# Half of a gate projection moved from the recurrence into the prompt attention

**Profile.** The page is one execution under the profiler, slowest core; times in us unless marked ns, Lnnn a source line. Parts: engine busy times, 40 slices in busy tenths (PEclk is TensorE's granted clock), DMA queues, the critical chain, the costliest instruction groups (busy, mean ns, idle before and its releaser), DMA issues. The chain is left out here.

```text
span 2918.2 us, 61299 instructions
## 1 busy us (share of the span) xinstructions
PE 2554.3 (88%) x23034; PEld 2264.0 (78%) x23034; DVE 1476.4 (51%) x2685; ACT 1013.3 (35%) x1985; POOL 491.6 (17%) x649
## 2 busy tenths in 40 slices
PE   6897875766789879999999798989999899999899
PEld 4895662333479857777777698979999899999898
DVE  4553432534435346666665454356666433666632
ACT  3333322323333333333333333234444332444332
POOL 0000006554200034444434100000000000000000
PEclk9996556767789979999999899989999999999999
DMA  4840006575465223233323564334444444444443
GB/s 167 269 120 11 0 28 226 197 234 192 162 200 151 74 57 76 71 75 76 76 73 76 176 197 134 120 108 147 150 147 146 131 150 139 147 151 146 127 156 109
DMA packets 369858, 378.70 MB, mean 130 GB/s; under 512 B 37626, under 2 KB 329549, under 8 KB 368409
## 3 DMA queue, kind: packets, MB, share of 16 engines
q1 hardware_dynamic: 363956, 358.77, 40.3%
q0 software_dynamic: 1296, 13.11, 1.2%
q10 hardware_dynamic: 4438, 4.40, 0.6%
HBM read 356.53 MB, written 27.94 MB: 132 GB/s over the span
## 5 line engine op out<-in xcount | busy, mean ns | idle before, releaser
L228 DVE TENSOR_TENSOR ffn_lo<-ffn_raw,ffn_hi 128x1024 fp32r<-128x1024 f32 x264 | 319.5, 1223 | 366.9 <-ACT ffn_hi L224 366.7
L224 ACT CAST ffn_hi<-ffn_raw 128x1024 fp32r<-128x1024 f32 x264 | 275.6, 1048 | 558.1 <-PE banks L340 522.1
L340 PE MATMUL banks<-n_hi,ffn_hi 128*128 128x320 f32 x1408 | 437.9, 311 | 15.8 <-DVE ffn_lo L228 15.8
L340 PE MATMUL banks<-n_lo_ffn,ffn_hi 128*128 128x320 f32 x1408 | 436.8, 310 | 0.0
L340 PE MATMUL banks<-n_hi,ffn_lo 128*128 128x320 f32 x1408 | 436.6, 310 | 0.0
L340 PEld LDWEIGHTS banks<-n_hi,ffn_hi 128*128 128x128 f32 x1408 | 265.9, 189 | 17.2 <-issue 17.0
L340 PEld LDWEIGHTS banks<-n_lo_ffn,ffn_hi 128*128 128x128 f32 x1408 | 265.9, 189 | 0.0
L340 PEld LDWEIGHTS banks<-n_hi,ffn_lo 128*128 128x128 f32 x1408 | 265.8, 189 | 0.0
L340 PE MATMUL banks<-g_hi,ffn_hi 128*128 128x320 f32 x704 | 219.9, 312 | 13.5 <-DVE ffn_lo L228 13.5
L2117 POOL TENSOR_TENSOR gate_low<-work,gate_high 128x512 fp32r<-128x512 f32 x128 | 167.7, 1311 | 339.2 <-ACT gate_high L1998 339.1
L340 PE MATMUL banks<-g_lo,ffn_hi 128*128 128x320 f32 x704 | 218.9, 311 | 0.0
(11 more groups left out here) (437 smaller groups left out, 5768.9 us busy)
## 6 DMA issues: line engine op xcount, KB each, us to landing
ffn_raw<-w_up SPq DMA_DIRECT2D x176, 512.0 KB, 3.5
ffn_raw<-w_down SPq DMA_DIRECT2D x88, 512.0 KB, 3.3
ring_attention<-cache_kv_sel SPq DMA_DIRECT2D x128, 256.0 KB, 3.6
work<-w_in SPq DMA_DIRECT2D x128, 256.0 KB, 2.8
work<-cache_kv_cmp SPq DMA_DIRECT2D x96, 256.0 KB, 3.6
shift_raw<-w_in SPq DMA_DIRECT2D x48, 512.0 KB, 3.6
qkv_raw<-w_in SPq DMA_DIRECT2D x40, 512.0 KB, 4.6
merge_raw<-w_out SPq DMA_DIRECT2D x32, 512.0 KB, 3.4
```

The lines of the kernel that those rows point to most:

```text
L224: self.nc.scalar.copy(self.hi[:, j % 4, :, 0:n], self.raw[:, j % 4, :, 0:n]).then_inc(self.rounded, 1)
L228: self.nc.vector.tensor_tensor(self.lo[:, j % 4, :, 0:n], self.raw[:, j % 4, :, 0:n], self.hi[:, j % 4, :, 0:n].bitcast(F32), ALU.subtract ...
L340: ins = nc.tensor.matmul(out, lhs, rhs, start=first and n == 0, stop=last and n == 2)
```

**Starting point.**

| what | value |
|---|---|
| median of 3 runs | 2923.83 us (2919.3 to 2931.64) |
| profiled execution, its own time | 2920.01 us |
| its span | 2918.2 us |
| TensorE matmul busy | 2554.3 us (88%) |
| VectorE / ScalarE / GpSimd busy | 1476.4 / 1013.3 / 491.6 us |
| DMA | 378.70 MB, mean 130 GB/s |

**Computes.**

```python
p = rms_norm(x, norm_g) @ w_in
p_q, p_cmp, p_sel, p_win, p_gate, p_shift, p_merge = jnp.split(p, _splits(PROJ_SIZES), axis=-1)
...
g_a, g_b = jnp.split(p_merge, 2, axis=-1)          # 2048 columns each
m = jax.nn.sigmoid(g_a) * (o_att @ w_a) + jax.nn.sigmoid(g_b) * (y_rw @ w_b)
h = x + m @ w_o
```

**Change tried.** The gate projection of the first branch (columns 0 to 2047 of `p_merge`, 16 result tiles, 64 granules, 256 products) is made in the prompt attention; the recurrence keeps the second branch (256 products, 32 in a turn instead of 64). The attention's loops over its four turns are unrolled, a copy of the low part of `n` is loaded again into the attention's work area, and the banks of PSUM are shared out anew: banks 2 and 3 hold the gate sums. Each attention turn has 16 granules, at fixed places between its steps.

```diff
+        nLp = overlay("n_lo_prompt", "ring", 6016, [P, KD, NT])
+        early_raw = [ringflat[:, 11136 + 512 * i:11648 + 512 * i].rearrange("p (a b) -> p a b", b=P) for i in range(4)]
+        early_high = [overlay(f"early_high{i}", "ring", 13184 + 512 * i, [P, 4, P]) for i in range(4)]
+        early_low = [overlay(f"early_low{i}", "ring", 15232 + 512 * i, [P, 4, P]) for i in range(4)]
+        early_out = [vo(NT) for _ in range(2)]
+        early_bank = (bank[3], bank[2])
...
+            @block.sync
+            def _(sp):
+                def store_early(t):
+                    sp.wait_ge(early_taken, t + 1)
+                    sp.dma_start(gate_kept[0, t, :, :], early_out[t % 2]).then_inc(early_stored[t % 2], 16)
+                for n in range(4 * TILES):
+                    t, k = n // 4, n % 4 * 4
+                    if n >= 4:
+                        sp.wait_ge(early_used, n - 3)
+                    cols = t // 2 * 256 + t % 2 * P
+                    sp.dma_start(early_raw[n % 4], gate_w[:, k:k + 4, cols:cols + P]).then_inc(early_landed[n % 4], 16)
+                    if n >= 10 and n % 4 == 2:
+                        store_early(n // 4 - 2)
...
+            @block.gpsimd
+            def _(pool):
+                for q in range(4):
+                    pool.dma_start(nLp[:, 4 * q:4 * q + 4, :], low_dram[:, 4 * q:4 * q + 4, :]).then_inc(low_in, 16)
+                for n in range(4 * TILES):
+                    pool.wait_ge(early_rounded, n + 1)
+                    nc.gpsimd.tensor_tensor(early_low[n % 4][:, :, :], early_raw[n % 4], early_high[n % 4][:, :, :].bitcast(F32), ALU.subtract).then_inc(early_cut, 1)
...
+                def granules(h, ns):
+                    for n in ns:
+                        n += 16 * h
+                        pe.wait_ge(early_cut, n + 1)
+                        if n == 0:
+                            pe.wait_ge(low_in, 64)
+                        if n % 4 == 0 and n >= 8:
+                            pe.wait_ge(early_taken, n // 4 - 1)
+                        for kk in range(4):
+                            k = n % 4 * 4 + kk
+                            last = three_passes(early_bank[n // 4 % 2][:, 0:NT], early_high[n % 4][:, kk, :], early_low[n % 4][:, kk, :],
+                                                nH[:, k, :], nLp[:, k, :], True, k == 0, k == KD - 1)
+                        last.then_inc(early_used, 1)
...
-                with pe.Fori(0, HPG) as h:
+                for h in range(HPG):
...
                     scores(0, h)
                     scores(1, h)
+                    granules(h, (0, 1))
...
                     PE.done("ctrans", last)
+                    granules(h, (2, 3))
...
                         if u + 2 < 8:
                             scores(u + 2, h)
+                        granules(h, ((4,), (5,), (6,), (8,), (9,), (11,), (12,), (14,))[u])
                         if u:
                             product(u - 1)
+                        granules(h, ((), (), (7,), (), (10,), (), (13,), ())[u])
                     product(7)
+                    granules(h, (15,))
...
+                def round_early(h, ns):
+                    for n in ns:
+                        n += 16 * h
+                        if n < 4 * TILES:
+                            act.wait_ge(early_landed[n % 4], 16 * (n // 4 + 1))
+                            nc.scalar.copy(early_high[n % 4][:, :, :], early_raw[n % 4]).then_inc(early_rounded, 1)
+                def take_early(t):
+                    act.wait_ge(early_used, 4 * t + 4)
+                    if t >= 2:
+                        act.wait_ge(early_stored[t % 2], 16 * (t // 2))
+                    nc.scalar.copy(early_out[t % 2], early_bank[t % 2][:, 0:NT]).then_inc(early_taken, 1)
...
                         AC.done(f"pt{u}", nc.scalar.copy(PT[:, u % 2, 0:2 * nk], bank[4 + u % 2][:, 0:2 * nk]))
+                        if u in (1, 3, 6):
+                            take_early(4 * h + (1, 3, 6).index(u))
+                        round_early(h, ((6,), (7,), (8,), (9, 10), (11,), (12, 13), (14,), (15, 16))[u])
```

In the recurrence (two of its places; the others change alike):

```diff
                 def turn(p, first, final):
-                    for n in range(16):
+                    for n in range(8):
                         gate_load(p, n)
...
                         PE.done(f"r1_{e}", last)
-                        gate(p, g0 + 4, 2)
+                        gate(p, g0 + 3, 1)
...
                         PE.done(f"rhat{e}", last)
-                        gate(p, g0 + 12, 2)
...
-                        gate(p, g0 + 16, 2)
...
                         PE.done(f"y{e}", last)
-                        gate(p, g0 + 18, 2)
...
-                        gate(p, 40 + (2 * c if c < 8 else c + 8), 2 if c < 8 else 1)
+                        gate(p, 16 + c, 1)
```

More of the change, by code:

```diff
@@ L653, in _layer @@
     attention = ExitStack()
+    placed("ring")
     ringflat = ring_of(attention, "ring_attention")
@@ L773, in prompt_attention @@
         U = range(8)
+        TILES = 16
+        nLp = overlay("n_lo_prompt", "ring", 6016, [P, KD, NT])
+        early_raw = [ringflat[:, 11136 + 512 * i:11648 + 512 * i].rearrange("p (a b) -> p a b", b=P) for i in range(4)]
+        early_high = [overlay(f"early_high{i}", "ring", 13184 + 512 * i, [P, 4, P]) for i in range(4)]
+        early_low = [overlay(f"early_low{i}", "ring", 15232 + 512 * i, [P, 4, P]) for i in range(4)]
+        assert v.at <= 6016 and 15232 + 2048 <= RING
+        vo = Carve(work, att_w)
+        early_out = [vo(NT) for _ in range(2)]
+        gate_w = a["w_in"].rearrange("l (k p) c -> p (l k) c", p=P)[:, :, C_MERGE:]
+        early_landed = [sem(f"eg_landed{i}") for i in range(4)]
+        early_stored = [sem(f"eg_stored{i}") for i in range(2)]
+        early_rounded, early_cut, early_used, early_taken = (sem(f"eg_{n}") for n in ("rounded", "cut", "used", "taken"))
+        low_in = top.enter_context(nc.semaphore("eg_low"))
+        early_bank = (bank[3], bank[2])
         PE = Steps(sem("pa_pe"), ["cmp", "s0", "s1", "ctrans"] + [x for u in U for x in [f"t{u}"] + [f"s{u + 2}"] * (u < 6) + [f"o{u - 1}"] * (u > 0)] + ["o7"])
@@ L784, in prompt_attention @@
         with nc.Block() as block:
+            @block.sync
[11 more added lines that the diff above has]
+                        store_early(n // 4 - 2)
+                for t in (TILES - 2, TILES - 1):
+                    store_early(t)
+                for i in range(2):
+                    sp.wait_ge(early_stored[i], 8 * TILES)
+            @block.gpsimd
[5 more added lines that the diff above has]
+                    nc.gpsimd.tensor_tensor(early_low[n % 4][:, :, :], early_raw[n % 4], early_high[n % 4][:, :, :].bitcast(F32), ALU.subtract).then_inc(early_cut, 1)
             @block.tensor
@@ L803, in _ @@
                         gp, e, qi, hs, nk = unit(u)
-                        last = mm(bank[2 + e][:, u * 4:u * 4 + 4], qs[hs, gp, qi * P:(qi + 1) * P], kcT[hs, gp, 0:NP_BLK], start=True, stop=True)
+                        last = mm((bank[2], bank[6])[e][:, 480 + u * 4:484 + u * 4], qs[hs, gp, qi * P:(qi + 1) * P], kcT[hs, gp, 0:NP_BLK], start=True, stop=True)
                     PE.done("cmp", last)
@@ L848, in _ @@
                     for qi in range(2):
-                        last = nc.tensor.transpose(bank[j % 4][:, qi * P:(qi + 1) * P], orow[:, qi, j * P:(j + 1) * P], ident)
+                        last = nc.tensor.transpose(bank[(0, 1, 4, 5)[j % 4]][:, qi * P:(qi + 1) * P], orow[:, qi, j * P:(j + 1) * P], ident)
                     last.then_inc(turned, 1)
@@ L854, in _ @@
                 AC.start(act)
-                with act.Fori(0, HPG) as h:
+                def round_early(h, ns):
[9 more added lines that the diff above has]
+                    nc.scalar.copy(early_out[t % 2], early_bank[t % 2][:, 0:NT]).then_inc(early_taken, 1)
+                for h in range(HPG):
                     act.wait_ge(PE.sem, PE.before(h))
+                    if h:
+                        take_early(4 * h - 1)
                     for gp in range(2):
-                        AC.done(f"q{gp}", nc.scalar.copy(qs[:, gp:gp + 1, :], qT[:, gp, ds(h, 1), :]))
+                        AC.done(f"q{gp}", nc.scalar.copy(qs[:, gp:gp + 1, :], qT[:, gp, h:h + 1, :]))
+                    round_early(h, (1,) if h else (0, 1))
                     act.wait_ge(DV.sem, DV.at("csub", h))
                     AC.done("cexp", nc.scalar.activation(ec, sc, ACT.Exp))
+                    round_early(h, (2, 3))
                     def exps(u):
@@ L874, in _ @@
                             AC.done("cpT", ins)
+                    round_early(h, (4,))
                     exps(0)
+                    round_early(h, (5,))
                     for u in U:
@@ L881, in _ @@
                         AC.done(f"pt{u}", nc.scalar.copy(PT[:, u % 2, 0:2 * nk], bank[4 + u % 2][:, 0:2 * nk]))
+                        if u in (1, 3, 6):
+                            take_early(4 * h + (1, 3, 6).index(u))
```

(87 more changed lines are left out.)

**Outcome.** New time over old: 0.9891, so faster.

| | before | changed |
|---|---|---|
| median of 4 runs each | 2925.39 us | 2890.68 us (2887.9 to 2900.5) |
| ratio, 95% interval | | 0.9891 (0.9876 to 0.9906) |
| span of the profiled execution | 2918.2 us | 2886.0 us |

The account below looks back on a forecast made before the run. The prediction took TensorE to bound the attention at half clock and to be 92% busy at full clock in the recurrence. 80 - 40 - 12 = 28 us less gave 2896 us, between 2850 and 2965.

Parts of the forecast that it names:

- That the clock would rise, and own work shrink: Prompt attention: dense products between steps raise the granted clock to nearly 1.0; own matrix work falls from 35 to 18 us.
- 40 us for the turns and 12 us for the start: Prompt attention: four turns go from about 40 to 50 us each; low-part reload, first granules and clock rise cost 12 us.
- 80 us back from the recurrence: Recurrence: 256 products removed give at most 113 us; some shows as idle in the triangular inverse, so 80 us return.
- The scan: Recurrence scan step: the vector add ends far ahead of the next start, so one product of two can go without a wait.
- its way to a slower kernel: Attention clock stays low or thinner recurrence loses full clock in stretches: some 80 us more, giving 2975 us; slower 0.25.

**Why the prediction was right, and where its reasons missed.**

The prediction said 2896 us, 28 us less; measured were 2890.68 us, 35 us less. The main cause of the outcome is TensorE's granted clock in the prompt attention. Before, the attention ran at 0.50 (1.2 GHz) though TensorE was busy 156.1 of 173.4 us; with 256 products of dense matmuls between its steps it ran at 0.94, and grew by only 49.5 us, while the recurrence gave back 86.3 us. When the same products were put in one row ahead of the attention's turns, they took 121 us, the turns stayed near half clock (0.51, 168 us), and the kernel took 2963.67 us, slower than before.

**That the clock would rise, and own work shrink.** Right. The prediction had the granted clock rise to nearly 1.0 and the attention's own matrix work halve. The price of the products near full clock is the 118.6 us that TensorE was busy with them when they stood in one row (at 0.98), 0.46 us each where 0.44 was reckoned. In the changed attention it was busy 212.1 us, so 93.5 us are left for the attention's own work, which took 156.1 us before: 62.6 us back (what the products themselves lost in the stretches at half clock is counted against it). Idle time fell from 17.3 to 10.8 us, 6.5 us back. 118.6 - 62.6 - 6.5 = 49.5 us, the measured growth. Nine tenths of what comes back are shorter busy time, one tenth is filled waits. With one matmul of three in each product the stage took 160.2 us, less than the 173.4 us with none, at a clock of 0.89: no filling of waits gives that, and unrolled turns with no products between their steps still took 168 us. The Trainium skill ("TensorE: Matmul & The Clock Gate", section "What's actually happening") says that half clock is the default and that activity releases it. This trace shows both levels, but also that busy time alone is no measure of that activity: 90% busy stood at 0.50.

**40 us for the turns and 12 us for the start.** The prediction had each of the four turns grow from 40 to 50 us, and 12 us more at the start. The total of 52 us is near the 49.5 us measured. The turns took 42.4, 42.4, 42.4 and 46.2 us before and 61.5, 54.8, 52.9 and 53.7 us after: 19.1 us more in the first and 10.1 us more on average in the other three, so the split is near too, with the start some 9 us instead of 12. Both levels were put too low: a turn was 43 us before on average, not 40, and the last three were 54 us after, not 50. Of the start, the wait for the low parts is 5.6 us, and up to 270 us the clock was still 0.50. After that it was at full but for two short stretches, 318 to 325 us (0.52) and 372 to 376 us (0.57), just behind the starts of the second and third turn. Own work that was forecast to halve fell by 40% over the stage; in the last turn, at 1.00 throughout, it fell by 46% (52.3 us busy less a quarter of 118.6 us, against 41.8 us; an estimate).

**80 us back from the recurrence.** Near in size (86.3), wrong in reason, so that the size is in part luck. The prediction took 113 us as the full price and left 33 us of it to idle time of TensorE behind VectorE in the triangular inverse. Idle time of TensorE grew only from 45.3 to 52.1 us, 6.8 us. Its busy time fell from 542.5 to 449.4 us, 93.1 us where the products alone are 118.6 us: 25.5 us went into longer busy time of what stays, with the clock at 0.91 instead of 0.98. 118.6 - 6.8 - 25.5 = 86.3 us. That all of the 25.5 us is the clock's is not shown: no run holds it apart from what a single product costs between small steps. With three quarters of the remaining products taken out too, the clock fell to 0.64 and the recurrence took 530.5 us, 29 us more than with them; TensorE's idle time grew by 39 us there, and its busy time fell by only 10 us. The prediction had a loss of clock in the recurrence only as its way to a slower kernel and put it at nothing in its sum; it came beside the gain.

**The scan.** The prediction said that one of two products could go from a scan step without a wait. Right. The step fell from 1.63 to 1.21 us, and TensorE's waits for VectorE's add in the scan did not grow (7.9 us before, 0.5 us after).

**What is left over.** 4.9 us more stand between the two stages, which the change does not touch; with the recurrence's half alone, and the attention as it was, 3.3 us more stood there. Five traces gave 622.7 (before), 624.1, 625.0, 626.0 and 627.6 us for this stretch of unchanged code, so it looks like spread of the executions; its cause stays open. The recurrence's half alone took 2839.29 us against 2918.18 us, 79 us less. With the attention's 50 us that makes 29 us less, against 35 us measured, so the two halves of the change add up within 6 us.

**What to carry to other kernels.**

Before work is moved between two stages, read the granted clock of both, not only the busy share: here a stage that was 90% busy was the cheap place for more work, because it was at half clock and dense matmuls between its steps raised it. Place them between the steps: in one row ahead of the stage they left it near half clock (0.51). Count both stages as time x clock; where that count is even (123 against 120 us here), the gain or loss is in the clocks. Take care how much is taken from a stage: taking out the first half of the products gave back 86 us, taking out three quarters of the rest cost 29 us. And cut a stage's mean clock into short windows before calling it a slow rise: a mean of 0.94 was full clock with three stretches at half.

**What the runs showed of the hardware.**

- TensorE can be 94% busy by the profile and stay at 0.50: float32 matmuls with moving sizes of 4 to 256 columns, a quarter of them transposes, and weight loads between them, in the attention's turns behind 121 us of dense work at 0.98. The row ended at 384 us; the clock was 0.56 from 386 to 388 us and 0.50 from 400 us on. Which of these matmuls leaves the clock low was not separated.
- Taking matmuls away can lengthen a stage: 576 of 8301 matmuls fewer, 29 us more, the clock at 0.64 instead of 0.91 (one run). The Trainium skill ("TensorE: Matmul & The Clock Gate", section "Loop structure matters more than you think") says that the loop nest decides whether matmuls keep the full clock, and its example is a long wait for a load between matmuls; here TensorE's longest wait is 3.8 us, its waits for VectorE are about 1.3 us or less on average, and the clock still fell.
- The clock of the mixed stage switched and did not creep: in the changed attention it was 0.50 to 270 us and 1.00 from there to 318 us; it rose while TensorE ran products without a gap. It fell to half twice more, at the start of the second and third turn, behind a wait of 1.3 us, the 16 matmuls of 4 columns and the first scores of the turn, and rose again while products ran. The fourth turn starts with the same steps and kept 1.00; why is open.
- At full clock the attention's own instructions do not take half their time: its 128x128 transposes took 272 instead of 421 ns, 0.65, and its busy time in a turn at 1.00 was 0.54 of that at 0.50 (an estimate).
